# Latent attention scored from split queries and keys, in a two-block model on one core

## The edit

The queries, the keys, the rotated queries and the rotated keys of the latent attention are kept as fp32r high and low parts, and each score tile is five fp32r products in place of two float32 ones. The rotated part of a head has 64 rows, so its high part stands on one half of the 128 rows and its low part on the other; one product over 128 rows against the keys' high part (which stand on both halves) covers two of the three terms. The 16 meta rows of the values are stacked (high, low and high in row groups of 80), the meta probabilities alike, so one fp32r product over 80 rows takes the place of the float32 one. The keys' parts lie in operand buffers. The first weights come in six pieces by the ScalarE queue and the first activations by the SyncE queue; the vector of gains is loaded in two parts. In the second block the order of some weight units, of the heads of the first layer and of the inputs of its output projection is another, its normalization goes in three groups in place of two, and the times of `TIMES` are set anew (left out here).

```diff
-FIRST_WEIGHTS = [(0, 0, 256), (0, 256, 256), (0, 512, 512), (1, 0, 512), (1, 512, 512)]
-FIRST_TILES = [(0, 1), (1, 1), (2, 2), (4, 2), (6, 2)]
+FIRST_WEIGHTS = [(0, 0, 256), (0, 256, 256), (0, 512, 256), (0, 768, 256), (1, 0, 512), (1, 512, 512)]
+FIRST_TILES = [(0, 1), (1, 1), (2, 1), (3, 1), (4, 2), (6, 2)]
...
+STACK = 80
+LOW_VALUES, LOW_PROBS = slice(64, 80), slice(32, 48)
+OUT2_INPUTS = (6, 7, 0, 1, 2, 3, 4, 5)
+SLOTS_0 = ((7, 9, 11), (8, 10, 12), (13, 15, 18), (14, 16, 19), (17, 19, 20), (17, 19, 21))
...
-            for h, slots in enumerate(((7, 9, 11), (8, 10, 12), (12, 14, 15), (13, 15, 16), (18, 20, 21), (18, 20, 21))):
+            for h, slots in enumerate(SLOTS_0):
                 diff_head(h, *(i + n for n in slots))
-            for group, t in enumerate((i + 17.3, i + 22.1)):
+            for group, t in enumerate((i + 14.3, i + 19.3, i + 22.1)):
...
-        SUB_GROUPS = (range(0, 4), range(4, 6))
+        SUB_GROUPS = (range(0, 2), range(2, 4), range(4, 6))
...
+            q_rot = [early_sb(f"rotated{h}", [P, T1], F32R) for h in range(HEADS)]
+            q_hi, q_lo = (early_sb(name, [P, HEADS, T1], F32R) for name in ("queries_hi", "queries_lo"))
+            kr_hi, kr_lo = (early_sb(name, [P, T1], F32R) for name in ("rotated_keys_hi", "rotated_keys_lo"))
+            V16 = [early_sb(f"meta_values{i}", [P, 512], F32R) for i in range(2)]
...
+        k_hi, k_lo = op_hi[2], op_lo[2]
+        P16 = [op_hi[1][0:STACK, 6 + i, :] for i in range(2)]
...
             def mla_scores(h):
...
-                    e.matmul(to, qn[:, h, q0:q0 + nq], kn[:, h, 0:nk], start=True, stop=False, skip_group_check=True)
-                    mm = e.matmul(to, qr[half:half + ROPE, pair_, q0:q0 + nq], kr[half:half + ROPE, 0, 0:nk],
-                                  start=False, stop=True, skip_group_check=True)
+                    qs, rows_ = slice(q0, q0 + nq), slice(half, half + ROPE)
+                    three(to, q_hi[:, h, qs], q_lo[:, h, qs], k_hi[:, h, 0:nk], k_lo[:, h, 0:nk], True, False)
+                    e.matmul(to, q_rot[h][:, qs], kr_hi[:, 0:nk], start=False, stop=False, skip_group_check=True)
+                    mm = e.matmul(to, q_rot[h][rows_, qs], kr_lo[rows_, 0:nk], start=False, stop=True,
+                                  skip_group_check=True)
...
             def mla_values(h):
...
-                e.matmul(o[:, 0:T1], V16[0:META, cs], pt[0:META, 0:T1], start=True, stop=False, skip_group_check=True)
+                e.matmul(o[:, 0:T1], V16[h // 4][0:STACK, h % 4 * P:(h % 4 + 1) * P], P16[h % 2], start=True, stop=False,
+                         skip_group_check=True)
...
+            def rotated_hi(v):
...
+                for m in (w.m0, w.m0 + 1):
+                    act.wait_ge("rotated", m)
+                    for i, half in enumerate((slice(0, ROPE), slice(ROPE, P))):
+                        copy(q_rot[2 * (m - 8) + i][half, :], temp[6 - m % 2][half, 0:T1], scale=1.0).then_inc(
+                            *done("rotated_hi", ("q_rot_hi", 2 * (m - 8) + i)))
...
+            def rotated_rest(v):
...
+                for m in (w.m0, w.m0 + 1):
+                    for i, (half, other) in enumerate(((slice(0, ROPE), slice(ROPE, P)), (slice(ROPE, P), slice(0, ROPE)))):
+                        to = q_rot[2 * (m - 8) + i]
+                        dve.wait_ge("q_rot_hi", 2 * (m - 8) + i)
+                        i = rest(to[other, :], temp[6 - m % 2][half, 0:T1], to[half, :])
...
+            def query_rest(v):
+                w = UNITS[v]
+                for m, b in zip((w.m0, w.m0 + 1), bank_of(v)):
+                    dve.wait_ge("q_hi", m)
+                    rest(q_lo[:, m, :], bank[b][:, 0:T1], q_hi[:, m, :]).then_inc(
+                        *done("queries_lo", ("q", m), ("evacuated", "a_uq", 0, m)))
+
+            def key_rest(v):
...
+                    rest(k_lo[:, m, :], bank[b][:, 0:T1], k_hi[:, m, :]).then_inc(
...
             def mla_norm(h):
...
-                    ts(prob[0:nq, at:at + nk], prob[0:nq, at:at + nk], st[0:nq, 4 * j + 2:4 * j + 3], ALU.mult).then_inc(
-                        *done("probabilities", ("mla_prob", h, j)))
+                    inverse = st[0:nq, 4 * j + 2:4 * j + 3]
+                    if j:
+                        ts(prob[0:nq, at + META:at + nk], prob[0:nq, at + META:at + nk], inverse, ALU.mult)
+                    to = prob[0:nq, STACK_AT[j]:STACK_AT[j] + STACK].rearrange("p (n t) -> p n t", t=META)
+                    ts(to[:, 0:5:2, :], prob[0:nq, at:at + META].unsqueeze(1).to_broadcast([nq, 3, META]), inverse,
+                       ALU.mult).then_inc(*done("probabilities", ("mla_prob", h, j)))
+
+            def meta_values_rest(v):
...
+                rest(lo, bank[b][LOW_VALUES, :], lo, meta_rows[LOW_VALUES]).then_inc(
+                    *done("values_lo", ("meta_values_lo", w.m0)))
+
+            def mla_turned(h):
+                lo = P16[h % 2][LOW_PROBS, :]
+                dve.wait_ge("mla_pt_hi", h)
+                rest(lo, bank[5][LOW_PROBS, 0:T1], lo).then_inc(*done("turns_lo", ("mla_pt_lo", h)))
...
-            e.dma_start(vec[:], vecs).then_inc(*done("vectors_landed", ("vectors",), by=16))
-            load_tiles(2)
+            e.dma_start(vec[:, 0:DT], vecs[:, 0:DT]).then_inc(*done("first_gains_landed", ("first_gains",), by=16))
+            for i in range(5):
+                v, a, size = FIRST_WEIGHTS[i]
+                e.dma_start(raw[v][:, a:a + size], stream[v, :, a:a + size]).then_inc(
...
-            load_tiles(0)
-            load_piece(0)
-            load_tiles(1)
-            load_piece(1)
-            load_piece(2)
-            load_tiles(3)
-            load_piece(3)
-            load_piece(4)
+            for i in range(len(FIRST_TILES)):
+                load_tiles(i)
+            load_piece(5)
             load_weights(2)
+            load(vec[:, DT:N_VEC], vecs[:, DT:N_VEC], "vectors_landed", "vectors")
```

More of the change, by code:

```diff
@@ L112, in weight_units @@
         rows_of("in2", layer, (2, 3, 8, 9))
-        halves("v2", layer, 14)
-        rows_of("in2", layer, (4, 5, 10, 11))
+        if layer == 0:
+            rows_of("in2", layer, (4, 5, 10, 11))
+            halves("v2", layer, 14)
+        else:
+            halves("v2", layer, 14)
+            rows_of("in2", layer, (4, 5, 10, 11))
         halves("v2", layer, 16)
@@ L157, in parts_of @@
     if w.kind == "a_in":
-        return "" if w.m0 < 2 and w.k0 == 0 else "vsf" if w.m0 < 5 else "vs"
+        return "" if w.m0 < 2 and w.k0 == 0 else "vsf" if w.m0 < 6 else "vs"
     if w.kind == "a_uq":
-        return "vs" if w.m0 >= 8 else "s"
-    if w.kind in ("a_v", "gates"):
+        return "vsf" if w.m0 >= 8 else "sf"
+    if w.kind == "a_v":
+        return "sf"
+    if w.kind == "gates":
         return "s"
@@ L167, in parts_of @@
     if w.kind in ("a_k", "a_out"):
-        return "s" if w.kind == "a_k" else "vsf"
+        return "sf" if w.kind == "a_k" else "vsf"
     if at_last(w):
@@ L190 @@
[L190 to L204, removed]
@@ L260 @@
-    ("vector", "total_out"): (251.6,),
+    ("scalar", "root"): (7.25, 12.1, 12.2, 33.5, 37.33, 74.33, 100.6, 164.67, 193.33),
+    ("scalar", "row"): (7.75, 12.4, 12.5, 34.67, 37.67, 78.67, 74.67, 100.8, 165.5, 193.67),
+    ("scalar", "latent_hi"): (12.6, 12.7, 12.8, 12.9, 16.17),
+    ("scalar", "meta_latent"): (20.4, 23.43),
+    ("scalar", "small"): (7.5,),
+    ("scalar", "lambda_exp"): (8.6,),
+    ("scalar", "mla_softmax"): (23.57, 23.71, 25.5, 28.1, 28.17, 28.3, 28.4, 28.5),
+    ("scalar", "mla_turned"): (24.33, 27.5, 28.13, 28.27, 28.37, 28.47, 28.53, 28.63),
@@ new lines @@
+    ("scalar", "mla_y"): (28.23, 28.2, 28.33, 28.43, 28.57, 28.67, 28.73, 28.77),
+    ("scalar", "memory"): (28.6, 28.8, 28.87, 28.93, 48.12, 48.38, 51.83, 56.5),
+    ("scalar", "taps"): (40.5, 43.6, 43.8, 43.4, 46.67, 47.5, 48.88, 51.17),
+    ("scalar", "inputs"): (48.5, 48.75, 57.25, 57.5),
+    ("scalar", "inputs_root"): (51.33, 51.5, 57.75, 58.8),
+    ("scalar", "silu_gates"): (56.25, 62.17),
+    ("scalar", "y_b"): (58.4, 58.6, 60.5, 58.2, 62.83, 62.33, 62.5, 62.67),
+    ("scalar", "softmax"): (76.5, 76.75, 78.17, 79.25, 80.67, 80.5, 82.25, 82.62, 86.43, 86.29, 86.57, 86.71,
+        91.08, 91.17, 91.25, 91.33, 168.08, 168.17, 168.25, 168.5, 174.07, 174.2, 174.33, 174.47, 177.5, 178.09,
+        178.36, 178.55, 184.07, 184.13, 184.27, 184.47),
@@ new lines @@
+    ("scalar", "softmax_scale"): (78.5, 78.33, 79.5, 80.33, 168.42, 168.58, 168.33, 168.67, 174.27, 174.53, 174.8,
+        174.67, 178.18, 178.45, 178.82, 178.91, 184.2, 184.33, 184.4, 184.67),
+    ("scalar", "turned"): (80.17, 79.75, 81.5, 80.83, 82.5, 85.17, 88.33, 88.67, 91.83, 91.67, 168.92, 168.83,
+        173.33, 174.13, 174.87, 174.73, 176.5, 177.75, 178.64, 178.73, 180.71, 180.43, 184.6, 184.53, 184.93,
+        184.87),
+    ("scalar", "y_2"): (82.12, 82.75, 173.67, 174.4, 177.25, 180.14, 180.57, 183.5, 184.8, 187.5),
@@ new lines @@
```

(182 more changed lines are left out.)

80 lines of the change are left out of this document (19 added, 61 removed), and 37 rows, old and new, of the table TIMES.

## The program it belongs to

```python
def mla_mixer(h, w_in, q_norm_g, kv_norm_g, w_uq, w_ukv, w_out):
    proj = h @ w_in
    q_lat, kv_lat, k_rope, gate = jnp.split(
        proj, [Q_LORA, Q_LORA + KV_LORA, Q_LORA + KV_LORA + QK_ROPE], axis=-1)
    q = (rmsnorm(q_lat, q_norm_g) @ w_uq).reshape(B, T, MLA_HEADS, QK_NOPE + QK_ROPE)
    q_nope, q_rope = q[..., :QK_NOPE], q[..., QK_NOPE:]        # 8 heads, 128 + 64
    kv = (rmsnorm(kv_lat, kv_norm_g) @ w_ukv).reshape(B, T, MLA_HEADS, QK_NOPE + V_HEAD)
    k_nope, v = kv[..., :QK_NOPE], kv[..., QK_NOPE:]
    ...
    q_rope = rotate_half_split(q_rope, cos[:, None, :], sin[:, None, :])
    k_rope = rotate_half_split(k_rope, cos, sin)
    attn = block_causal_attention(q_nope, q_rope, k_nope, k_rope, v)
    y = attn.reshape(B, T, MLA_WIDTH) * jax.nn.silu(gate)
    return y @ w_out

# in block_causal_attention, with a causal mask:
        s = (jnp.einsum('bqhd,bkhd->bhqk', qn, k_nope, preferred_element_type=jnp.float32)
             + jnp.einsum('bqhr,bkr->bhqk', qr, k_rope, preferred_element_type=jnp.float32)) * scale
        p = jax.nn.softmax(s, axis=-1)
        return jnp.einsum('bhqk,bkhd->bqhd', p.astype(v.dtype), v)
```

## Where the time went without the edit

| | |
|---|---|
| time, median of 3 | 840.16 us |
| profiled execution: its time, its span | 838.93 us, 837.1 us |
| TensorE (PE) busy in the span | 820.2 us (98%) |
| VectorE (DVE) busy | 561.4 us (67%) |
| ScalarE (ACT) busy | 531.9 us (64%) |
| the chain that ended last | PE 82%, ACT 8%, DVE 6%, issue 2%, DMA 1% |

### One profiled run, no edit

The page is one execution under the profiler, slowest core; times in us unless marked ns, Lnnn a source line. Parts: engine busy times, 40 slices in busy tenths (PEclk is TensorE's granted clock), DMA queues, the critical chain, the costliest instruction groups (busy, mean ns, idle before and its releaser), DMA issues.

```text
span 837.1 us, 16103 instructions
## 1 busy us (share of the span) xinstructions
PE 820.2 (98%) x6626; PEld 786.6 (94%) x6626; DVE 561.4 (67%) x1008; ACT 531.9 (64%) x964; POOL 0.2 (0%) x4
## 2 busy tenths in 40 slices
PE   8999999999999998899999999999999999999996
PEld 7997769999999898899999999999999999999996
DVE  6785667799897887577646464778567656446644
ACT  7668756679977878766454544678766654444542
POOL 0000000000000000000000000000000000000000
PEclk9999999999999999999999999999999999999998
DMA  8544213646563334457654653645245546537621
GB/s 316 190 138 164 91 37 101 227 152 225 180 226 125 129 119 134 134 189 238 195 177 121 232 201 107 221 145 183 78 145 182 159 151 245 176 151 249 204 76 51
DMA packets 41656, 137.39 MB, mean 164 GB/s; under 512 B 4464, under 2 KB 9072, under 8 KB 41584
## 3 DMA queue, kind: packets, MB, share of 16 engines
q1 hardware_dynamic: 40320, 135.21, 48.7%
q10 hardware_dynamic: 1264, 1.16, 0.4%
HBM read 135.31 MB, written 1.05 MB: 163 GB/s over the span
## 4 chain that ended last, share of the span: by engine, by line
PE 82%; ACT 8%; DVE 6%; issue 2%; DMA 1%; DVEq 0%; SPq 0%; ACTq 0%
PE bank L694 23%; PE bank L696 23%; PE bank L695 23%; ACT weights_hi L1061 2%; PE bank L980 2%; DVE weights_lo L1516 1%; PE bank L699 1%; PE bank L700 1%; PE bank L701 1%; ACT operand_hi L1061 1%; DMA weights_raw<-stream_dram 1%; PE bank L932 1%; PE bank L933 1%; DVE arena L1516 1%; DVE temp L1516 1%
## 5 line engine op out<-in xcount | busy, mean ns | idle before, releaser
L694 PE MATMUL bank<-operand_hi,weights_hi 128*128 128x256 f32 (+1 forms) x1860 | 528.4, 284 | 4.2 <-DVE operand_lo L1522 2.3
L696 PE MATMUL bank<-operand_hi,weights_lo 128*128 128x256 f32 (+1 forms) x1860 | 525.6, 283 | 0.0
L695 PE MATMUL bank<-operand_lo,weights_hi 128*128 128x256 f32 (+1 forms) x1860 | 525.4, 282 | 0.0
L694 PEld LDWEIGHTS bank<-operand_hi,weights_hi 128*128 128x128 f32 x1860 | 351.2, 189 | 10.4 <-issue 6.0
L1061 ACT ACTIVATE weights_hi<-weights_raw 128x1024 fp32r<-128x1024 f32 (+3 forms) x255 | 258.5, 1039 | 148.5 <-PE bank L696 107.4
L696 PEld LDWEIGHTS bank<-operand_hi,weights_lo 128*128 128x128 f32 x1860 | 351.7, 189 | 0.0
L695 PEld LDWEIGHTS bank<-operand_lo,weights_hi 128*128 128x128 f32 x1860 | 349.6, 188 | 0.0
L1516 DVE TENSOR_TENSOR weights_lo<-weights_raw,weights_hi 128x1024 fp32r<-128x1024 f32 (+3 forms) x255 | 298.7, 1199 | 42.9 <-ACT weights_hi L1061 42.4
L1516 DVE TENSOR_TENSOR operand_lo<-temp,operand_hi 128x512 fp32r<-128x512 f32 (+2 forms) x48 | 28.1, 601 | 48.4 <-ACT operand_hi L1061 48.4
L1522 DVE SCALAR_TENSOR_TENSOR temp<-bank,rows 128x512 f32<-128x512 f32 x32 | 21.8, 688 | 54.4 <-PE bank L696 52.0
L699 PE MATMUL bank<-weights_hi,operand_hi 128*128 128x256 f32 (+1 forms) x140 | 41.5, 297 | 0.0
(11 more groups left out here) (182 smaller groups left out, 647.8 us busy)
## 6 DMA issues: line engine op xcount, KB each, us to landing
weights_raw<-stream_dram SPq DMA_DIRECT2D x244, 512.0 KB, 4.5
weights_raw<-stream_dram SPq DMA_DIRECT2D x6, 384.0 KB, 3.6
temp<-memT_dram SPq DMA_DIRECT2D x8, 256.0 KB, 3.9
weights_raw<-stream_dram SPq DMA_DIRECT2D x3, 256.0 KB, 5.4
residual<-xT_dram ACTq DMA_DIRECT2D x2, 272.0 KB, 4.5
constants<-consts_dram SPq DMA_DIRECT2D x1, 536.0 KB, 7.6
out_dram<-residual SPq DMA_DIRECT2D x4, 128.0 KB, 2.1
out_dram<-residual ACTq DMA_DIRECT2D x4, 128.0 KB, 2.3
```

Source lines behind the costliest of these rows:

```text
L694: e.matmul(to, w_h, x_h, start=start, stop=False, skip_group_check=True)
L695: e.matmul(to, w_h, x_l, start=False, stop=False, skip_group_check=True)
L696: return e.matmul(to, w_l, x_h, start=False, stop=stop, skip_group_check=True)
```

## Forecast, written ahead of the run

TensorE was taken to bound the kernel where the change acts. About 13 us gross (scores 8, meta values 3.5, other parts 1 to 2) less about 7 given back: 840 - 13 + 7 = 834 us, range 827 to 842.

## Measured

New time over old: 0.9877, so faster.

The changed kernel takes 830.12 us (median of four, 829.93 to 830.58) against 839.76 us before (here the median of four, one run more than in the table above); the ratio is 0.9877, with a 95% interval of 0.9862 to 0.9892. It is 9.6 us faster, more than the 6 us that were forecast and inside the range. The time and span of the profiled execution are 830.58 and 828.8 us.

What follows compares the result with a forecast made beforehand.

Steps and rivals of the forecast that it cites:

- The main step: Eight latent heads: TensorE, busy all 34.00 us from 78 to 112 us, bounds the kernel; main removal is its time.
- scores 1.0 us cheaper per head: Latent heads' scores: five split products per tile take 1.45 us a head against 2.48, 8 us in all.
- The rival that I had named: Latent scores: products under 256 columns run no faster split than whole, saving only some 3 us; slower overall given 0.16.
- The bad case: Scores save only some 3 us and VectorE's 18 us land fully on the query-to-softmax chain: near 846 us; slower 0.16.
- the meta values' product 3.5 us cheaper in eight heads: Latent heads: this product of 272 columns falls from 0.65 to about 0.2 us, 3.5 us over eight heads.
- seven of 13 us given back in waits for VectorE: Latent stretch: 18 us new VectorE work against 9 us idle left makes TensorE wait, returning about 7 of 13 us.
- the other parts 1 to 2 us together: First loads split over two queues and heads of the second block rearranged: 1 to 2 us together.

## Looking back

### Why the total was near while its terms were off

The kernel became 9.6 us faster (839.76 to 830.12 us). In the latent attention TensorE had 7.5 us less to do, and 2.0 us of that came back as idle time; in the second block's first layer its idle time fell by 3.4 us. By the runs, three parts made the gain: the second block's new order alone gave 4.2 us (840.0 us, measured beside it, to 835.84 with only that part), the split scores 2.9 us (830.12 with them, 832.97 with whole scores in the same kernel), and the stacked meta values, with first loads and step times, 2.9 us by difference (835.84 to 832.97). No kernel had the stacked values alone.

The main step held: TensorE was the limit of the latent attention, and cheaper products there shortened the kernel. Four sizes were wrong.

*Forecast: scores 1.0 us cheaper per head.* They became 0.32 us cheaper, 2.16 us against 2.48. I had priced all five split products of a tile by the pace of full-row products, 1.45 us a head. The fifth product has 64 rows where its neighbours have 128, and neither its weights nor those of the product behind it were loaded ahead: in the two wide tiles it began some 0.21 us after its forerunner and the next one 0.26 to 0.32 us after it, where full-row products follow at 0.11 to 0.13 us. Why the loads did not run ahead the runs do not show. With that one product run over all 128 rows a head's scores took 1.50 us, the latent stage became another 5.1 us shorter, and the kernel took 827.0 us. The rival that I had named, narrow split products being no faster than whole ones, fell with it: full-row products of 144 columns follow at 0.11 to 0.12 us, and a whole one took 0.44 us. Its price for the scores, some 3 us saved in place of 8, came about all the same, by this other cause. (The bad case that I had put near 846 us adds up to about 850 by its own terms: 840, less 8 of gross gain, plus 18 of VectorE work.)

On loads, the Trainium skill says in "TensorE: Matmul & The Clock Gate", section "LDWEIGHTS (loading the stationary operand)", that their time goes by the columns and not by the rows. The trace agrees on the rows: 0.18 us for 64 rows and 0.19 us for 128, both of 128 columns. With 16 columns a load took 0.09 us, so the time falls with the columns, though not in proportion. The same page of the Trainium skill, section "The mechanism" of its part on row and column tiling, says in its list of what overlaps that a load overlaps running products only where the row groups differ; its first paragraph also lets a load into the background weight buffer go ahead. The trace goes against the first taken alone: loads over all rows started some 0.12 us before their products, under a full-row product, and the load on 64 of the 128 rows was recorded only with its own product.

*Forecast: the meta values' product 3.5 us cheaper in eight heads.* The product itself fell as forecast, from 0.65 to 0.21 us, but the gross was larger. It is read where heads follow one another without projections between them, from the first score product of one head to that of the next. Before the change:

```profile
106.13 0.21 PE L932 MATMUL bank<-arena 128*16 128x16 f32 x2
...
110.87 0.21 PE L932 MATMUL bank<-arena 128*16 128x16 f32 x2
```

with whole scores and stacked values:

```profile
100.50 0.22 PE L977 MATMUL bank<-queries_lo,queries_hi 128*16 128x16 f32 x2
...
104.57 0.21 PE L977 MATMUL bank<-queries_lo,queries_hi 128*16 128x16 f32 x2
```

in the changed kernel:

```profile
102.48 0.25 PE L733 MATMUL bank<-operand_hi,queries_hi 128*16 128x16 f32 x1
...
106.15 0.25 PE L733 MATMUL bank<-operand_hi,queries_hi 128*16 128x16 f32 x1
```

and with the fifth score product on all rows:

```profile
97.60 0.25 PE L733 MATMUL bank<-operand_hi,queries_hi 128*16 128x16 f32 x1
...
100.60 0.25 PE L733 MATMUL bank<-operand_hi,queries_hi 128*16 128x16 f32 x1
```

The cycle fell from 4.74 to 4.07 us with whole scores and stacked values, 0.67 us a head, 5.4 us in eight. Of that 0.44 us are the product's own; most of the rest came off its neighbours. The product of 16 rows had started 0.21 us after its forerunner, the stacked one of 80 rows starts after 0.03 us; and the product behind started with its own load before (both at 110.02 us), while after the change its load runs 0.13 us ahead (105.45 to 105.58 us). That is read from the traces alone; no run took it apart. The latent stage as a whole became only 2.8 us shorter with stacked values and whole scores: TensorE stood idle 2.6 us in it against 1.0, most of it (2.0 us) waiting for VectorE in the last heads; the rest of the difference was not traced.

*Forecast: seven of 13 us given back in waits for VectorE.* The added work was sized well (18.1 us measured, 17 to 18 forecast), the loss was not: TensorE's waits in the whole latent stage rose from 1.0 to 2.9 us. The split scores brought 9.7 of the 18.1 us (VectorE busy 89.7 us with them, 80.0 us with whole scores), and TensorE's idle time rose by 0.5 us with them (from 2.6 to 3.0 us). I had set the new work against VectorE's idle time in the 68 us around the heads, 21 us. The stage from the latent norms to the memory attention is 106 us long and had 34 us. With VectorE busy 89.4 of 95.4 us the version with full rows was still 5.1 us faster there, so VectorE did not set the pace of that stage in the changed kernel.

*Forecast: the other parts 1 to 2 us together.* The second block's order alone was worth 4.2 us. Most of that was idle time of TensorE in the second block's first layer, which fell from 5.1 to 1.7 us, and its waits were in the trace of before: TensorE stood idle 2.3 us for the low parts of operands, 0.8 and 0.8 us for scores and 0.7 us for values between 320 and 350 us. I gave that layer little because the stretch that I had looked at, 225 to 320 us, holds only 0.4 us of waits. Which piece (slots, groups, order of inputs, step times) took them away was not tried apart. Of the first loads no gain shows: the sums of the latent norms began at 34.30 us before, at 34.62 us after, and at 35.12 us with the old loads and only the second block changed.

Scores were put 5.4 us too high (8.0 against 2.6 in eight heads), the loss to VectorE 5 us too high, the stacked values 2 us and the second block about 3 us too low; that the sum came within 4 us is luck in part, as these errors cancel.

### What to carry to other kernels

Price a matmul by the start-to-start time in the mix in which it will stand: one product on 64 rows amid products on 128 cost 0.22 us more than the same product padded to full rows (0.67 us for three, in a head's cycle of 3.67 against 3.00 us). Where the other half of the rows holds data that may be added, run all rows. Set new work on a side engine against its idle time over the whole stretch in which its work can move, and read the waits of every stage that a diff touches, however small its part looks: here 3.4 us of TensorE's idle time in the second block were left out of the forecast.

### What the runs showed of the hardware

- A float32 product of 272 columns took 0.65 us from start to start, one in fp32r 0.13 us in a stream of full-row products: five split products on full rows (0.77 us to the next instruction) are cheaper than two whole ones (1.31 us).
- Where a 64-row product stood among products of 128 rows, no weights were loaded ahead, neither into it nor out of it: both loads are recorded with their own products (80.30 and 79.61 us), while loads between full-row products ran some 0.12 us ahead. Behind the 80-row product the next load ran 0.13 us ahead.
- Full-row products with 16 stationary and 16 moving columns followed one another at 0.02 to 0.03 us; the 64-row one among them started 0.10 us after its forerunner, and at 0.02 to 0.03 us when it ran on all rows.
